# Norms, key stores and masks of a two-layer hybrid decoder step moved into neighbouring phases

### Which function is being tuned?

```
h = rms_norm(x, g);   rms_norm(x, g) = x * rsqrt(mean(x*x) + 1e-6) * g
# layer 1 mixer: q, k, v = split(h @ w_qkv); the rows of k are an output
z = q @ k.T / 8 + bias;  att[t,s] = sigmoid(z[t,s]) * prod_{s<j<t}(1 - sigmoid(z[t,j]))
x = x + (att @ v) @ w_out
x = x + memory_xattn(rms_norm(x, g_mem), ...)
# feed-forward, D_FF = 2816
h = rms_norm(x, g_ffn);  x = x + (silu(h @ w_gate) * (h @ w_up)) @ w_down
```

### What does the change do?

Five things change together. (1) The norm of the first feed-forward is made inside `samples_ahead`, between its groups, and its weight ring has 4 slots instead of 7; the first weight tile is loaded there too. (2) In the second feed-forward the input is X times gain without the root; it is split in the phase in front (`project`), and the root multiplies the gate and up products afterwards. (3) The key tiles are projected before the query tiles, and the keys are turned and stored during the query tiles. (4) The masks of the attention are made inside its own phase. (5) In the attention the sums of cached logits come after the value products of a step, and 90 small matmuls with no user of their result stand in step 0. The core of the diff:

```diff
+def keep_busy(pe, g, out, n):
+    for _ in range(n):
+        pe.matmul(out, g.identb[:, :], g.identb[:, :], start=True, stop=True)
...
-def norm_scalar(...), norm_tensor, normed_low, normed_ready, norm_vector, norm_pool
...
 # project (output product in front of the second ffn), per tile m
+    act.activation(to.hi[:, m, :], g.X[:, m, :], ACT.Copy, scale=g.par[:, gains + m:gains + m + 1]).then_inc(s.next_high, 1)
+    dve.scalar_tensor_tensor(to.lo[:, m, :], g.X[:, m, :], g.par[...], to.hi[:, m, :].bitcast(F32), ALU.mult, ALU.subtract)
...
 # project_normed, stick-breaking: keys first, turned behind k = 2, 4, 6 of tiles 9 to 14
+    def turn_keys(pe, n):
+        ...
+        for j in range(4):
+            last = pe.transpose(ps[0:w, 6 + half, j * P:(j + 1) * P], keys.tiles[4 * half + j][:, blk * P:blk * P + w], g.ident[:, :])
+    tile_products(pe, s, ps, W, x, kt, m, lambda k: [turn_keys(pe, n) for n in key_groups(m, k)])
...
 # ffn, first block (score: the first feed-forward)
-    norm_tensor(pe, s, g, ps, room, N)
-    if score:
-        spread(0)
+    pe.wait_ge(s.w_high, 1)
+    for k in range(DT):
+        if k == DT - 1 and not score:
+            square_sums()
+            pe.wait_ge(s.last_high, 1)
+        for a in range(2):
+            ...
+            first_part(k, a)
+    if score:
+        spread(0)
+    pe.wait_ge(s.w_low, 1)
+    for k in range(DT):
+        last = first_part(k, 2)
+    if not score:
+        spread_root()
 # ffn, second feed-forward only: the root behind the products
+    dve.tensor_tensor(split(gate), out_of(...), split(root[:, :]), ALU.mult).then_inc(s.gate_root, 1)
+    dve.tensor_tensor(split(whole), out_of(...), split(root[:, :]), ALU.mult).then_inc(s.up_root, 1)
+    dve.tensor_tensor(whole, whole, gate, ALU.mult).then_inc(s.hid_raw, 1)
...
-AHEAD = 7
+AHEAD = 4
 # samples_ahead
+    pool.tensor_tensor(H.lo[:, k, :], two[k % 2], H.hi[:, k, :].bitcast(F32), ALU.subtract).then_inc(s.p_low, 1)
+    if n == ROOT_AT.sums:
+        prompt_sums()
+    if n == ROOT_AT.spread:
+        prompt_spread()
...
-        sb_store_keys(nc, g, d, ps, QK)
...
 # sb_attention, TensorE, per step
-    for _, b in planned(step, "tri"): ...
     values(step - 1)
     for b, n in pairs[:1]:
         value_pair(b, n)
+    for _, b in planned(step, "tri"): ...
+    if step == 0:
+        keep_busy(pe, g, ps[:, OUT, 0:P], 90)
```

More of the change, by code:

```diff
@@ L267, in cut @@
     return (2, N // 2) if N == T else (3, N // 3)
[L270 to L288, removed]
@@ L291, in norm_tensor @@
[L291 to L305, removed]
@@ L415, in tile_products, with next_low, project @@
     last.then_inc(s.product, 1)
-def project(nc, g, ps, tiles, kt, x, split, sums=None, reload=None, ahead=None):
+def next_low(dve, s, g, following, m):
+    to, gains = following
+    dve.wait_ge(s.next_high, m + 1)
+    dve.scalar_tensor_tensor(to.lo[:, m, :], g.X[:, m, :], g.par[:, gains + m:gains + m + 1], to.hi[:, m, :].bitcast(F32),
+                             ALU.mult, ALU.subtract)
+def project(nc, g, ps, tiles, kt, x, split, sums=None, reload=None, ahead=None, following=None):
     M = len(tiles)
@@ L425, in project @@
         with phase(nc, ("w_in", 2), "ahead", "w_high", "w_low", "product", "taken", "x_high", "x_low", "x_back",
-                   "squared", "added") as (s, block):
+                   "squared", "added", "next_high") as (s, block):
             @block.sync
@@ L483, in _, with key_groups, key_slot, project_normed @@
                 for m in range(M):
+                    if following is not None and m >= 2:
+                        next_low(dve, s, g, following, m - 2)
                     dve.wait_ge(s.product, m + 1)
                     dve.tensor_tensor(cols3(g.X[:, m, :]), bank3(ps, 3 * (m % 2)), cols3(g.X[:, m, :]), ALU.add).then_inc(s.taken, 1)
+                if following is not None:
+                    next_low(dve, s, g, following, M - 2)
 UNSCALED = 2
-def project_normed(nc, g, ps, tiles, x, places, gains, sums, sq, root=None, root_rows=None, spill=None, after_spill=None, early=(), ahead=()):
+KEY_GROUPS = 2 * (TT + 1)
+KEY_FROM = DT + 1
+def key_groups(m, k):
+    first = 3 * (m - KEY_FROM) + k // 2 - 1
+    return [first] if m >= KEY_FROM and k in (2, 4, 6) and first < KEY_GROUPS else []
+def key_slot(blk):
+    return blk % TT
+def project_normed(nc, g, ps, tiles, x, places, gains, sums, sq, root=None, root_rows=None, spill=None, after_spill=None, early=(), ahead=(), keys=None):
     kt, M = DT, len(tiles)
@@ L499, in project_normed, with store_keys, take_keys @@
         with phase(nc, ("w_in", 2), "ahead", "w_high", "w_low", "product", "taken_act", "taken_dve", "x_high", "x_low",
-                   "squared", "added", "summed", "rooted", "inverted", "spread", "root_in", "row_made", "row_taken", "spilled", "early") as (s, block):
+                   "squared", "added", "summed", "rooted", "inverted", "spread", "root_in", "row_made", "row_taken", "spilled", "early",
+                   "turned", "keys_act", "keys_dve", ("keys_out", 2)) as (s, block):
+            def store_keys(sp, blocks):
+                for blk in blocks:
+                    sp.wait_ge(s.keys_act, blk + 1)
+                    sp.wait_ge(s.keys_dve, blk + 1)
+                    if blk < TT:
+                        sp.dma_start(keys.to_prompt[blk * P:(blk + 1) * P, :], keys.rows[:, blk, :]).then_inc(s.keys_out[min(blk, 1)], 16)
+                    else:
+                        sp.dma_start(keys.to_samples, keys.rows[0:NS, key_slot(blk), :]).then_inc(s.keys_out[1], 16)
+            def turn_keys(pe, n):
+                blk, half = n // 2, n % 2
+                w = P if blk < TT else NS
+                if n < 2:
+                    pe.wait_ge(s.taken_dve, DT - by_act)
+                else:
+                    pe.wait_ge(s.keys_dve if half else s.keys_act, n // 2)
+                for j in range(4):
+                    last = pe.transpose(ps[0:w, 6 + half, j * P:(j + 1) * P], keys.tiles[4 * half + j][:, blk * P:blk * P + w], g.ident[:, :])
+                last.then_inc(s.turned, 1)
+            def take_keys(eng, copy, n, done):
+                blk, half = n // 2, n % 2
+                w = P if blk < TT else NS
+                eng.wait_ge(s.turned, n + 1)
+                if n < 2:
+                    eng.wait_ge(s.spilled, 16)
+                if blk == TT:
+                    eng.wait_ge(s.keys_out[0], 16)
+                copy(keys.rows[0:w, key_slot(blk), half * 512:(half + 1) * 512], ps[0:w, 6 + half, :]).then_inc(done, 1)
             @block.sync
@@ L513, in _ @@
                     sp.wait_ge(s.early, 16 * len(early))
+                if keys is not None:
+                    store_keys(sp, range(TT - 2))
                 if ahead:
@@ L518, in _ @@
                     sp.wait_ge(s.ahead, 16 * len(ahead))
+                if keys is not None:
+                    store_keys(sp, range(TT - 2, TT + 1))
+                    sp.wait_ge(s.keys_out[0], 16)
+                    sp.wait_ge(s.keys_out[1], 16 * TT)
             @block.tensor
@@ L560, in _ @@
                 for m in range(M):
+                    if keys is not None:
+                        for n in [n for k in range(kt) for n in key_groups(m, k) if n % 2 == 0]:
+                            take_keys(act, lambda o, i: act.activation(o, i, ACT.Copy), n, s.keys_act)
                     act.wait_ge(s.product, m + 1)
@@ L600, in _ @@
                         dst, scale = places[m]
+                        if keys is not None:
+                            for n in [n for k in range(kt) for n in key_groups(m, k) if n % 2]:
+                                take_keys(dve, lambda o, i: dve.tensor_copy(o, i), n, s.keys_dve)
                         dve.wait_ge(s.product, m + 1)
@@ L664, in b_pages, with ffn_first, ffn @@
     return g.pages[0:1, at:at + 1]
-def ffn(nc, g, d, ps, layer, N, sums, score=None, ahead=None):
+def ffn_first(d, layer):
+    return weight_blocks(d.w_ffn_gate[layer], DT)[:, :, 0:P]
+def ffn(nc, g, d, ps, layer, N, H, gate, sums, score=None, ahead=None):
     nb, w = cut(N)
@@ L772, in load @@
                     act.dma_start(block_of(raw[j % 2], j), source(j)).then_inc(s.w_in[j % 2], 16)
[L774 to L779, removed]
-                load(1)
-                norm_scalar(act, s, g, ps, room, H, N, first_two)
+                load(1)
+                high(0)
+                if not score:
+                    act.activation(H.hi[:, DT - 1, :], g.X[:, DT - 1, :], ACT.Copy, scale=g.par[:, gains + DT - 1:gains + DT]).then_inc(s.last_high, 1)
+                    act.activation(gate, g.X[:, DT - 1, :], ACT.Square).then_inc(s.squared, 1)
+                high(1)
+                load(2)
+                if not score:
+                    act.wait_ge(s.summed, 1)
+                    act.activation(rms[:, :], ps[0:32 * nb, 6, 0:w], ACT.Sqrt, scale=1.0 / D, bias=g.epsc[0:32 * nb, 0:1]).then_inc(s.rooted, 1)
+                    for n in range(nb):
```

(150 more changed lines are left out.)

84 lines of the change are left out of this document (43 added, 41 removed).

### What does the profiler show before the change?

How to read it: one execution, slowest core, us unless ns; L and a number is a source line. 1 busy time by engine, 2 the same in 40 slices (tenths; PEclk the granted TensorE clock), 3 DMA queues, 4 the chain that set the end, 5 groups by cost and what they waited for, 6 DMA issues and landing times. The chain is left out here.

```text
span 3913.6 us, 65091 instructions
## 1 busy us (share of the span) xinstructions
PE 3581.3 (92%) x27312; PEld 3011.5 (77%) x27312; DVE 1805.8 (46%) x1951; ACT 1006.9 (26%) x1509; POOL 1117.7 (29%) x659
## 2 busy tenths in 40 slices
PE   7997888898968999999999968888998899999998
PEld 7995777695825888888799944444695799999998
DVE  4545666434405777777731146667534321111212
ACT  3314111221402111111130135555422421111111
POOL 2125222121204777777621100000120321221221
PEclk9997888899968999999999989999999999999999
DMA  4110000222095777777521257768522111111111
GB/s 137 38 38 11 8 8 8 76 92 97 22 367 176 246 249 239 244 242 241 195 92 38 71 191 284 297 257 312 189 87 97 33 46 47 49 44 49 49 44 65
DMA packets 323595, 496.67 MB, mean 127 GB/s; under 512 B 24158, under 2 KB 218987, under 8 KB 322792
## 3 DMA queue, kind: packets, MB, share of 16 engines
q1 hardware_dynamic: 208208, 423.22, 31.0%
q10 hardware_dynamic: 115096, 69.29, 5.9%
HBM read 465.80 MB, written 26.68 MB: 126 GB/s over the span
## 5 line engine op out<-in xcount | busy, mean ns | idle before, releaser
L873 PE MATMUL ps<-h_ffn_hi,w_hi 128*128 128x344 f32 (+1 forms) x1760 | 444.8, 351 | 12.3 <-POOL h_ffn_lo L311 10.1
L873 PE MATMUL ps<-h_ffn_lo,w_hi 128*128 128x344 f32 (+1 forms) x1760 | 442.6, 349 | 0.0
L873 PE MATMUL ps<-h_ffn_hi,w_lo 128*128 128x344 f32 (+1 forms) x1760 | 441.4, 349 | 0.0
L394 POOL TENSOR_TENSOR w_lo<-first_tile,w_hi 128x1024 fp32r<-128x1024 f32 (+3 forms) x63 | 111.4, 1772 | 1028.4 <-ACT w_hi L381 787.8
L761 POOL TENSOR_TENSOR k_ring<-k_ring,query_rows 128x1024 f32<-128x1024 f32 x160 | 398.6, 2518 | 3.6 <-DMA k_ring<-in_cache_sb_k 3.5
L811 DVE TENSOR_REDUCE cache_logits<-k_ring 128x16 f32<-128x1024 f32 x256 | 307.8, 1220 | 134.7 <-POOL k_ring L761 131.4
L873 PEld LDWEIGHTS ps<-h_ffn_hi,w_hi 128*128 128x128 f32 x1760 | 310.5, 189 | 48.5 <-issue 17.1
L873 PEld LDWEIGHTS ps<-h_ffn_lo,w_hi 128*128 128x128 f32 x1760 | 312.3, 189 | 27.8
L873 PEld LDWEIGHTS ps<-h_ffn_hi,w_lo 128*128 128x128 f32 x1760 | 309.2, 189 | 27.7
L719 POOL TENSOR_TENSOR w_lo<-first_tile,w_hi 128x1024 fp32r<-128x1024 f32 (+1 forms) x68 | 158.8, 2336 | 493.4 <-ACT w_hi L767 493.4
L719 POOL TENSOR_TENSOR w_lo<-w_raw,w_hi 128x1024 fp32r<-128x1024 f32 (+1 forms) x68 | 158.8, 2335 | 390.8 <-ACT w_hi L767 387.1
(11 more groups left out here) (545 smaller groups left out, 6896.4 us busy)
## 6 DMA issues: line engine op xcount, KB each, us to landing
k_ring<-in_cache_sb_k SPq DMA_DIRECT2D x256, 512.0 KB, 4.6
v_ring<-in_cache_sb_v SPq DMA_DIRECT2D x256, 512.0 KB, 6.2
first_tile<-in_w_ffn_gate ACTq DMA_DIRECT2D x44, 512.0 KB, 4.1
w_raw<-in_w_ffn_up ACTq DMA_DIRECT2D x44, 512.0 KB, 3.9
ahead_w<-in_w_ffn_gate SPq DMA_DIRECT2D x5, 2048.0 KB, 19.7
ahead_w<-in_w_ffn_up SPq DMA_DIRECT2D x5, 2048.0 KB, 19.9
w_raw<-in_w_ffn_down ACTq DMA_DIRECT2D x20, 512.0 KB, 3.5
first_tile<-in_w_ffn_down ACTq DMA_DIRECT2D x20, 512.0 KB, 4.6
```

Of the source, the lines that this page charges most:

```text
L394: pool.tensor_tensor(W[m % 2].lo[:, ks, :], raw[m % 2][:, ks, :], W[m % 2].hi[:, ks, :].bitcast(F32), ALU.subtract).then_inc(s.w_low, 1)
L873: last = pe.matmul(ps[:, (q % slots) * nb + n, 0:w], wp, xp[:, n * w:(n + 1) * w], start=k == 0 and a == 0, stop=k == kt - 1 and a == 2)
```

### How long did it take before?

| | |
|---|---|
| median of 3 runs | 3926.18 us (3922.0 to 3926.34) |
| profiled execution, its time | 3915.31 us |
| its span | 3913.6 us |
| mean granted clock of TensorE | 0.947 |
| TensorE busy | 3581.3 us (92%) |
| VectorE / ScalarE / GpSimd busy | 1805.8 / 1006.9 / 1117.7 us |
| DMA | 496.67 MB, mean 127 GB/s |

### Faster or slower?

New time over old: 0.9877, so faster.

The changed kernel takes 3874.12 us (median of 4 runs, 3871.08 to 3881.65) against 3926.26 us (4 runs); the ratio of the two is 0.9877, with a 95% interval of 0.9865 to 0.9889. It is 52 us by the medians; 3880 were forecast.

What follows compares the result with a forecast made beforehand. TensorE was taken to bound most of the span, with time to gain where it stands still between phases or runs at half clock. Gains 17 + 13 + 9 + 3 + 6 = 48 us, 2 held back: 3926 - 46 = 3880 us, range 3862 to 3900.

Steps and rivals of the forecast that it cites:

- First feed-forward: Between last query copy and first product: with the norm made ahead, products begin 18 us earlier, at half clock; gain 17 us.
- Keys and masks: Between values and attention: both phases go, a hand-over stays, 22 us; 72 turns between products cost 9 us; net 13 us.
- Order of the sums: In attention: moving sums of cached logits behind value products hides most of TensorE's 13.4 us wait for VectorE; gain 9 us.
- filler: In attention: the filler matmuls warm TensorE's clock; gain 3 us.
- Second feed-forward: At its start: products about 11 us earlier, less square sums, root spreading and 3 us of longer chains; gain 6 us.
- The way to 3940 us: Slower if four slots starve weights ahead of first feed-forward and turned keys stall TensorE at 18 groups; chance of slower 0.02.

### Why was the prediction right, and where its terms were off?

The prediction was 3880 us, from a sum of 48 us with 2 held back; 3874 us were measured, inside 3862 to 3900. The main cause of the gain is that work which TensorE waited for between phases is made in the phases ahead: put back one at a time, the norm of the first feed-forward lengthened its stage by 19.7 us, the keys and masks theirs by 12.0 and the norm of the second feed-forward its own by 7.2, together 39 of the 52 us. A shorter attention adds some 12 us in a typical execution; there the sum came out, but its reasons did not, and that is luck. Stage by stage, from the second trace of the kernel before (a typical execution, span 3924.1 us) and the second of the changed one (3872.3 us):

| stage | before | after | gain | forecast |
|---|---|---|---|---|
| last query copy to next layer's input | 772.7 | 752.9 | 19.8 | 17 |
| query and key projection | 196.1 | 204.0 | -7.9 | -9 |
| values | 105.0 | 106.7 | -1.7 | 0 |
| last value product to first logits | 26.0 | 5.0 | 21.0 | 22 |
| first to last logits product | 507.2 | 495.3 | 11.9 | 9 + 3 |
| second feed-forward | 777.0 | 769.8 | 7.2 | 6 |
| all other stages | | | 1.5 | 0 |
| whole span | 3924.1 | 3872.3 | 51.8 | 48 |

*First feed-forward, forecast 17 us; 19.8.* Right in mechanism, 3 us small. The products were to start 18 us earlier, behind a hand-over and one split of weights; the gap from the last query copy to the first product fell from 24.8 to 5.7 us. With this norm alone put back the stage took 19.7 us more by the trace. The forecast that the norm hides in the phase ahead, even with four weight slots, held: that phase ends where it did.

*Keys and masks, forecast 13 us net; 11.4.* Two phases left, 21.0 us of them gone with one hand-over kept, and the 72 turns (transposes of key blocks) between products cost 7.9 us, near the 46 in 5 us that the old phase showed at a granted clock of 0.96. With keys and masks put back alone, these stages took 12.0 us more. The 1.7 us in the values were not foreseen: TensorE's clock rose later there, at the same products. They are not a price of the turns: with the first norm alone put back, which leaves the turns in the projection, the values took 105.1 us. The first 10 us of the values, in the changed kernel, the kernel before and that variant (stretch, length, busy of five engines, then the granted clock, 0.54, 0.83 and 0.83):

```profile
2147.00:2157.00 10.00, 9.05 (x42) 8.64 (x43) 1.01 (x2) 2.37 (x5) 2.55 (x2) 0.54 0.44 133
```

```profile
2159.00:2169.00 10.00, 9.16 (x59) 8.59 (x60) 1.86 (x4) 2.26 (x4) 2.50 (x2) 0.83 0.44 129
```

```profile
2170.00:2180.00 10.00, 8.77 (x56) 8.09 (x57) 1.75 (x4) 2.46 (x5) 2.54 (x2) 0.83 0.45 134
```

*Order of the sums 9 us, filler 3 us; 11.9 together.* The sum was right, and by luck, for both reasons were off. The 9 us were to come from hiding the wait for the cached sums, the 3 us from a warmer clock. The filler, which was to warm it, gives 0 us: the attention took 495.3 us with and without it, since the clock fell to 0.50 again in the waits behind it. TensorE's wait for the cached sums fell only from 13.4 to 7.6 us. Between the second trace of the kernel before and the changed kernel without filler, at the same 3338 products, TensorE stood still 3.2 us less (67.15 to 63.92) and was busy 8.7 us less (440.05 to 431.38), at a granted clock of 0.93 instead of 0.90: nearly the reverse of the forecast, 3 us from waits and 9 from the clock. With the old order put back (and no filler) the attention took 504.0 us, at 0.91. That the new order keeps the clock up because its waits are shorter fits these runs, but was not isolated; and the old order alone doesn't make the clock low, since the first trace of the kernel before had 496.6 us at 0.93.

*Second feed-forward, forecast 6 us; 7.2.* With its norm put back the stage went from 769.8 to 777.0 us, the very time of the kernel before. The first product was to come 11 us earlier, and the rest of the stage to give 5 us back; it came 11.9 us earlier (6.2 us behind the last products of the phase ahead instead of 18.1), which leaves 4.7 us given back.

*The way to 3940 us*, by a weight stream that runs dry with four slots and by turned keys that stall TensorE, together worse than the gain of 48 us, did not come about: the phase with four slots took no longer than the 162.7 us of the kernel before, and the turns cost 8 us.

*What nearly misled.* The times that the prediction read came from an execution of the kernel before that took 3915 us; its 35 timed executions took 3914.7 to 3934.0 us, with a median of 3924.8. That trace shows an attention of 496.6 us, and a second trace of the same program 507.2. By the first pair of traces the new order would be worth 1.4 us, and this is what I believed until the order was put back on the chip. An estimate from all timed executions speaks for more: the medians, 3924.8 and 3874.2 us (8 executions of the changed kernel), differ by 50.6, of which the table has 39.9 outside the attention, so that some 11 are left for it. The Trainium skill, TensorE: Matmul & The Clock Gate, Part 1: The HAM clock gate, says that the number of slow products at the start of a kernel varies from run to run of the same kernel. The two traces show the like at the start of the attention: over its first 10 us and the same 16 products the granted clock was 0.67 in the first and 0.50 in the second.

```profile
2290.90:2300.90 10.00, 5.12 (x16) 2.03 (x16) 5.22 (x4) 5.07 (x6) 0.00 (x0) 0.67 0.84 274
```

```profile
2290.10:2300.10 10.00, 5.17 (x16) 2.02 (x16) 5.23 (x4) 5.07 (x6) 0.00 (x0) 0.50 0.83 274
```

### What carries over to other kernels?

Where a phase opens with a norm whose inputs exist earlier, make it inside the phase ahead, where that phase has room, or apply the root after the products; what remains between phases is the hand-over, here some 4 us. A filler of 90 small matmuls brought the clock to 1.00 here and gained nothing, since a wait of 5.62 us followed and the clock was at 0.50 behind it; look at what TensorE waits for behind a filler before it is put in. Before a difference of 10 us is read from two traces, compare the traced executions' own times with the medians, and trace the older kernel twice.

### What did the hardware show that was not expected?

The granted clock of TensorE in the attention, a stage with many short waits, is not a property of the program: two executions of one kernel, with the same products and nearly the same waits, had 0.93 and 0.90 over 500 us, and 10.6 us between them. In the second, pauses of 1.15 and 0.71 us with few products between them were followed by 10 us at 0.68; in the first, much the same pauses (1.15 and 0.72 us) were followed by 10 us at 1.00. With the old order of the sums of cached logits three traces show an attention of 496.6, 504.0 and 507.2 us, with the new order five show 495.2 to 497.0; whether the new order is always so steady is open.
